# Six whole column tiles ahead of the seven-product pairs, and a row end in one pass over each row tile

## What was changed

The column stages take six tiles whole instead of four (`WHOLE = 6`), so each has one pair less, and the terms stand behind other tiles. At a row stage's eviction ScalarE squares each bank with a running sum, and VectorE multiplies each bank by the gain into Y; ScalarE's plain copies and VectorE's are gone. The row end then makes X = Y * s + X in one instruction for each row tile, and is cut into six portions that stand between chunks. The transposes in the middle are cut into two portions of four. X is loaded back in the second step (`x_at`) and not ahead of the stage's chunks (`begin`).

```diff
class RowsEnd:
     def __init__(self, k, name, Y, X, gain, XN, junk, norm, st):
-        self.k, self.name, self.Y, self.X, self.gain, self.XN, self.norm = k, name, Y, X, gain, XN, norm
-        self.stats = Stats(k, name, junk)
-        self.st = lambda kind, tp: k.stat(st + (8 if kind == "x" else 0) + 2 * tp, 2)
-    def seconds(self, tp):
-        return (tp - 1, tp) if self.norm and tp % 2 else ()
-    def scalar(self, e, tp, *ready):
-        e.wait_ge(*ready)
-        self.stats.scalar(e, ("y", tp), self.Y, (2 * tp, 2 * tp + 1), self.st("y", tp))
-        for q in self.seconds(tp):
-            e.wait_ge(("x", self.name, q))
-            self.stats.scalar(e, ("x", q), self.X, (2 * q, 2 * q + 1), self.st("x", q))
-    def vector(self, e, tp, *ready):
-        X, Y, st = self.X, self.Y, self.st("y", tp)
-        self.stats.vector(e, ("y", tp), st)
-        e.wait_ge(*ready)
+        self.k, self.name, self.Y, self.X, self.gain, self.XN, self.junk, self.norm, self.st = k, name, Y, X, gain, XN, junk, norm, st
+    def parts(self, half, cb, n=1):
+        at = self.st + 8 * half + 4 * cb
+        return self.k.ST[:, at:at + 4 * n]
+    def x_stat(self, tp):
+        return self.k.ST[:, self.st + 16 + 2 * tp:self.st + 18 + 2 * tp]
+    def square(self, e, cb, t, group):
+        e.wait_ge(("mm", group), ("squared", self.name, t - 1, cb) if t % 4 else None)
+        at = self.parts(t // 4, cb)[:, t % 4:t % 4 + 1]
+        e.op.activation(self.junk[:, 0:512], self.k.out(group), ACT.Square, accum_out=at).then_inc(
+            *e.event(self.name + "_act", ("squared", self.name, t, cb)))
+    def take(self, e, cb, t, group):
+        e.wait_ge(("squared", self.name, t, cb))
+        c = slice(512 * cb, 512 * cb + 512)
+        e.op.tensor_tensor(self.Y[:, t, c], self.k.out(group), self.gain[:, c], ALU.mult).then_inc(*e.event(self.name + "_dve", ("read", group)))
+    def sum(self, e, half):
+        e.wait_ge(("squared", self.name, 4 * half + 3, 0), ("squared", self.name, 4 * half + 3, 1))
+        y = self.parts(half, 0)
+        e.op.tensor_tensor(y, y, self.parts(half, 1), ALU.add).then_inc(*e.event(self.name + "_dve", ("sum", self.name, half)))
+    def root(self, e, half):
+        e.wait_ge(("sum", self.name, half))
+        y = self.parts(half, 0)
+        e.op.activation(y, y, ACT.Sqrt, scale=1.0 / 1024, bias=self.k.eps(0)).then_inc(*e.event(self.name + "_act", ("root", self.name, half)))
+    def rstd(self, e, half):
+        e.wait_ge(("root", self.name, half))
+        y = self.parts(half, 0)
+        e.op.reciprocal(y, y).then_inc(*e.event(self.name + "_dve", ("rstd", self.name, half)))
+    def add(self, e, tp, *ready):
+        half, X, Y = tp // 2, self.X, self.Y
+        e.wait_ge(("rstd", self.name, half), *ready)
+        for t in (2 * tp, 2 * tp + 1):
+            e.wait_ge(*[("read", g) for g in self.groups(t)])
+            s = self.parts(half, 0)[:, t % 4:t % 4 + 1]
+            e.op.scalar_tensor_tensor(X[:, t, :], Y[:, t, :], s, X[:, t, :], ALU.mult, ALU.add).then_inc(
+                *e.event(self.name + "_dve", ("x_row", self.name, t), *([("x", self.name, tp)] if t % 2 else [])))
+    def x_square(self, e, tp):
+        st = self.x_stat(tp)
         for m in range(2):
             t = 2 * tp + m
-            e.op.scalar_tensor_tensor(Y[:, t, :], Y[:, t, :], st[:, m:m + 1], self.gain, ALU.mult, ALU.mult).then_inc(
-                *e.event(self.name + "_dve", ("gained", self.name, t)))
-            e.wait_ge(("gained", self.name, t))
-            x = e.op.tensor_tensor(X[:, t, :], X[:, t, :], Y[:, t, :], ALU.add)
-            if m == 0:
-                x.then_inc(*e.event(self.name + "_dve", ("x_row", self.name, t)))
-            else:
-                x.then_inc(*e.event(self.name + "_dve", ("x", self.name, tp)))
-        for q in self.seconds(tp):
-            st = self.st("x", q)
-            self.stats.vector(e, ("x", q), st)
-            for m in range(2):
-                t = 2 * q + m
-                e.op.tensor_scalar(self.XN[:, t, :], X[:, t, :], st[:, m:m + 1], None, ALU.mult).then_inc(
-                    *e.event(self.name + "_dve", ("xn", self.name, t)))
+            e.wait_ge(("x_row", self.name, t), ("x_squared", self.name, t - 1) if t % 4 else ("squared", self.name, t + 3, 1))
+            e.op.activation(self.junk, self.X[:, t, :], ACT.Square, accum_out=st[:, m:m + 1]).then_inc(
+                *e.event(self.name + "_act", ("x_squared", self.name, t)))
+        e.wait_ge(("x_squared", self.name, t))
+        e.op.activation(st, st, ACT.Sqrt, scale=1.0 / 1024, bias=self.k.eps(0)).then_inc(*e.event(self.name + "_act", ("x_root", self.name, tp)))
+    def x_norm(self, e, tp):
+        st = self.x_stat(tp)
+        e.wait_ge(("x_root", self.name, tp))
+        e.op.reciprocal(st, st).then_inc(*e.event(self.name + "_dve", ("x_rstd", self.name, tp)))
+        e.wait_ge(("x_rstd", self.name, tp))
+        for m in range(2):
+            t = 2 * tp + m
+            e.wait_ge(("x_row", self.name, t))
+            e.op.tensor_scalar(self.XN[:, t, :], self.X[:, t, :], st[:, m:m + 1], None, ALU.mult).then_inc(
+                *e.event(self.name + "_dve", ("xn", self.name, t)))
+    PORTIONS = 6
+    def scalar(self, e, half, n):
+        if n == 0:
+            self.root(e, half)
+        if n in (2, 3) and self.norm:
+            self.x_square(e, 2 * half + n - 2)
+    def vector(self, e, half, n, x_in):
+        if n == 0:
+            self.sum(e, half)
+        elif n == 1:
+            self.rstd(e, half)
+            self.add(e, 2 * half, x_in(2 * half))
+        elif n == 2:
+            self.add(e, 2 * half + 1, x_in(2 * half + 1))
+        elif n in (3, 4) and self.norm:
+            self.x_norm(e, 2 * half + n - 3)
...
class Rows:  # __init__
-        self.marks = {(2, 0): 0, (2, 1): 1} if self.n < 8 else {(2, 1): 0, (2, 4): 1}
-        self.middle_at = (3, 2)
+        end.groups = lambda t: [(name, cb, t) for cb in range(2)]
+        self.marks = {(2, n): n for n in range(end.PORTIONS)} if self.n > 4 else {(2, 0): 0, (2, 1): 1, (2, 2): 2, (2, 3): 3, (3, 0): 4, (3, 1): 5}
+        self.middle_at = {(3, 2): 0, (3, 3): 1}
+        self.x_at = (1, 0) if self.n <= 4 else (1, 2)
...
-                if (i, p) == self.middle_at:
-                    middle(e)
+                if (i, p) in self.middle_at:
+                    middle(e, self.middle_at[i, p])
...
     def evict(self, e, i):
         e.wait_ge(self.free)
-        for j, group in enumerate(self.groups(*self.steps[i])):
-            if (j % 2 == 0) == (e is self.k.act):
-                _, cb, t = group
-                e.wait_ge(("mm", group))
-                copy(e, self.Y[:, t, cb * 512:(cb + 1) * 512], self.k.out(group)).then_inc(*e.event(f"{self.name}_{e.name}", ("read", group)))
+        for group in self.groups(*self.steps[i]):
+            _, cb, t = group
+            if e is self.k.act:
+                self.end.square(e, cb, t, group)
+            else:
+                self.end.take(e, cb, t, group)
     def scalar(self, e, middle):
         for i in range(4):
             for p in range(self.n):
                 self.stream.scalar(e, self.slot[i, p] + self.stream.SLOTS)
                 if (i, p) in self.marks:
-                    self.end.scalar(e, self.marks[i, p], self.ready(self.marks[i, p]))
-                if (i, p) == self.middle_at:
-                    middle(e)
+                    self.end.scalar(e, 0, self.marks[i, p])
+                if (i, p) in self.middle_at:
+                    middle(e, self.middle_at[i, p])
             self.evict(e, i)
         self.stream.scalar(e, self.upto + 8)
-        for tp in (2, 3):
-            self.end.scalar(e, tp, self.ready(tp))
+        for n in range(self.end.PORTIONS):
+            self.end.scalar(e, 1, n)
     def vector(self, e, middle, x_in):
         for i in range(4):
             for p in range(self.n):
                 self.stream.vector(e, self.slot[i, p] + self.stream.SLOTS)
                 if (i, p) in self.marks:
-                    tp = self.marks[i, p]
-                    self.end.vector(e, tp, self.ready(tp), x_in(tp))
-                if (i, p) == self.middle_at:
-                    middle(e)
+                    self.end.vector(e, 0, self.marks[i, p], x_in)
+                if (i, p) in self.middle_at:
+                    middle(e, self.middle_at[i, p])
             self.evict(e, i)
         self.stream.vector(e, self.upto + 8)
-        for tp in (2, 3):
-            self.end.vector(e, tp, self.ready(tp), x_in(tp))
-    def sync(self, e, begin=None):
+        for n in range(self.end.PORTIONS):
+            self.end.vector(e, 1, n, x_in)
+    def sync(self, e, x_back=None):
         self.stream.sync(e, self.at + 8)
-        if begin is not None:
-            begin(e)
         for i in range(4):
             for p in range(self.n):
                 self.stream.sync(e, self.slot[i, p] + self.stream.SLOTS + 4)
```

(74 more changed lines are left out.)

## The computation

```python
def rms_norm(x, g):                                   # rms_norm_2 is the same
    return x * lax.rsqrt(jnp.mean(x * x, axis=-1, keepdims=True) + NORM_EPS) * g

# first block (mod gives the gt, sh, sc vectors)
x = x + gt_m * rms_norm(y_lat, g_post_mix[l])        # y_lat = concat(...) @ w_out
h2 = modulate(rms_norm(x, g_pre_ffn[l]), sh_f, sc_f)
x = x + gt_f * rms_norm(swiglu(h2, w_gate[l], w_up[l], w_down[l]), g_post_ffn[l])
# second block
proj = rms_norm_2(x, pre_mix_g[l]) @ w_in[l]          # 42 column tiles of 128
...
x = x + rms_norm_2(merged @ w_out[l], post_mix_g[l])
hf = rms_norm_2(x, pre_ffn_g[l])
u = jnp.square(jax.nn.relu(hf @ w_up[l])) @ w_down[l]
x = x + rms_norm_2(u, post_ffn_g[l])
```

## Baseline

| what | value |
|---|---|
| time, median of 2 runs | 3612.84 us (3607.17 to 3618.52) |
| the profiled execution: its time, its span | 3614.48 us, 3612.7 us |
| busy: TensorE, VectorE, ScalarE | 3383.5 us (94%), 2011.1 us (56%), 1502.2 us (42%) |
| granted TensorE clock, mean | 0.957 |
| chain of waits: TensorE, VectorE, ScalarE, DMA, issue | 81%, 10%, 5%, 2%, 2% |
| read from and written to memory | 276.88 MB, 67.11 MB |

### Its profile

One profiled execution on the slowest core, in us unless ns is written; L12 is line 12 of the kernel. 1 busy time (PEld: TensorE's weight loads), 2 busy tenths in 40 slices (PEclk: granted clock), 3 DMA queues, 4 the chain that ended last, 5 costly groups with the idle time before them and its releaser, 6 DMA issues.

```text
span 3612.7 us, 42707 instructions
## 1 busy us (share of the span) xinstructions
PE 3383.5 (94%) x16718; PEld 2640.5 (73%) x16718; DVE 2011.1 (56%) x3332; ACT 1502.2 (42%) x2653; POOL 0.2 (0%) x4
## 2 busy tenths in 40 slices
PE   8977999898999998989998999898879989999998
PEld 7444666677888787878885678787864778887876
DVE  4325666567665546665554765655534475544554
ACT  2033555554333345533334544444321365544443
POOL 0000000000000000000000000000000000000000
PEclk9987999999999999999996999999989999999999
DMA  7310000232222455433333000000012423346664
GB/s 284 135 38 6 1 1 1 67 111 67 83 78 85 166 195 197 133 104 113 103 102 137 16 22 1 19 19 1 1 70 100 155 98 100 114 154 208 192 201 160
DMA packets 249016, 346.76 MB, mean 96 GB/s; under 512 B 11120, under 2 KB 140784, under 8 KB 245616
## 3 DMA queue, kind: packets, MB, share of 16 engines
q1 hardware_dynamic: 248816, 344.04, 28.7%
HBM read 276.88 MB, written 67.11 MB: 95 GB/s over the span
## 4 chain that ended last, share of the span: by engine, by line
PE 81%; DVE 10%; ACT 5%; DMA 2%; issue 2%; SPq 0%; DVEq 0%; ACTq 0%
PE ps L199 79%; DVE M L2615 1%; PE ps L1146 1%; ACT SQJ L261 1%; DMA wr<-in_w_down 1%; DVE wl L387 1%; DVE X L451 1%; DVE Yf L448 1%; ACT wh L363 1%; DMA wr<-hid 0%; DVE NM L1911 0%; ACT ffn_h L656 0%; ACT ffn_h_plain L647 0%; DVE ffn_h L662 0%; DVE QT L1929 0%
## 5 line engine op out<-in xcount | busy, mean ns | idle before, releaser
L387 DVE TENSOR_TENSOR wl<-wr,wh 128x512 fp32r<-128x512 f32 x785 | 512.4, 688 | 613.8 <-ACT wh L363 610.8
L363 ACT ACTIVATE wh<-wr 128x512 fp32r<-128x512 f32 x785 | 457.5, 623 | 688.7 <-PE ps L199 518.1
L199 PE MATMUL ps<-ffn_h,wh 128*128 128x512 f32 x2160 | 669.8, 391 | 24.4 <-ACT u L891 20.7
L199 PEld LDWEIGHTS ps<-ffn_h,wh 128*128 128x128 f32 x2160 | 407.1, 189 | 111.9 <-ACT u L891 21.5
L199 PE MATMUL ps<-ffn_h,wl 128*128 128x512 f32 x1080 | 421.8, 391 | 0.0
L199 PE MATMUL ps<-in_h,wh 128*128 128x512 f32 x1192 | 368.3, 390 | 11.1 <-ACT u L891 9.6
L199 PE MATMUL ps<-wh,wh 128*128 128x512 f32 x864 | 338.5, 392 | 18.7 <-DVE wl L387 18.7
L199 PE MATMUL ps<-wl,wh 128*128 128x512 f32 x864 | 337.8, 391 | 0.0
L199 PE MATMUL ps<-wh,wl 128*128 128x512 f32 x864 | 337.5, 391 | 0.0
L199 PE MATMUL ps<-M,M 128*128 128x128 f32 (+1 forms) x2176 | 297.4, 297 | 37.4 <-DVE ybT L2777 16.6
L199 PEld LDWEIGHTS ps<-M,M 128*128 128x128 f32 (+1 forms) x2176 | 278.2, 203 | 57.7 <-DVE ybT L2777 18.0
(11 more groups left out here) (343 smaller groups left out, 5087.9 us busy)
## 6 DMA issues: line engine op xcount, KB each, us to landing
wr<-hid SPq DMA_DIRECT2D x108, 512.0 KB, 3.9
wr<-in_w_down SPq DMA_DIRECT2D x108, 512.0 KB, 4.4
wr<-in_w_up SPq DMA_DIRECT2D x54, 512.0 KB, 5.4
hid<-ob SPq DMA_DIRECT2D x108, 256.0 KB, 2.3
wr<-in_w_in SPq DMA_DIRECT2D x42, 512.0 KB, 4.8
kept<-ob SPq DMA_DIRECT2D x84, 256.0 KB, 2.0
late<-in_w_ada SPq DMA_DIRECT2D x16, 1024.0 KB, 4.8
wr<-in_w_out SPq DMA_DIRECT2D x32, 512.0 KB, 4.0
```

The lines of the kernel that those rows point to most:

```text
L199: return e.op.matmul(out, left, right, start=start, stop=stop, skip_group_check=True)
L363: e.op.activation(self.rows(s)[0], src, ACT.Copy).then_inc(*e.event(self.name + "_act", ("w_high", self.name, s)))
L387: e.op.tensor_tensor(lo, src, hi.bitcast(F32), ALU.subtract).then_inc(*e.event(self.name + "_dve", ("w_low", self.name, s), *done))
```

## A guess before measuring

TensorE bounds the kernel, except for idle hand-overs from row to column stages and from column stages to down projections. 28 + 20 + 5 + 6 - 8 = 51 us saved gives about 3562 us, 8 times in 10 between 3542 and 3588.

## Timing with the edit

The kernel now needs 1.5% less time.

The changed kernel took 3560.8 to 3567.1 us where the kernel before took 3607 to 3625 us; the ratio is 0.9851, 95% interval 0.9829 to 0.9873. Executions in which the mixer between the two blocks, which the change doesn't touch, ran partly at 1.2 GHz (granted clock 0.50 from 2000 to 2200 us in the trace of one; four of ten of the kernel before, seven of eleven of the changed one, whose median over all is therefore 3674.83 us) are left out here and in the experiments, but for one kernel that is read by its stages.

A forecast was written before the change was run, and what follows sets the result against it.

The forecast's parts named there:

- Of 33.5 us of idle time between a row stage and its column stage 28 go: Row-to-column hand-overs: two more whole tiles put 22 us of matmuls ahead of the waiting product; 28 of 33.5 us go.
- The copy that the product waits for stands behind VectorE's row end and operand terms: Same hand-overs: ScalarE's copy of p1 stands behind VectorE's row end and operand terms, 30.2 us in three waits.
- Of 25.5 us of waiting at the down projections 20 go: Column stage to down projection: loading X in the second step, behind a stock of weights, saves 20 of 25.5 us.
- the prediction's contrary case: Terms stay late behind longer evictions, the 4 MB stall the second step, 8 us of matmuls are paid: about 3625 us.
- Short gaps, 6 us, a guess: TensorE's short gaps: spreading row end and transposes may save 6 us more, a guess.
- The last 18 us, 5 us less: Kernel's end: VectorE is busy 10.8 us, mostly two passes over four row tiles; half of it, 5 us, goes.
- 36 matmuls more, 8 us: Three column stages: 96 matmuls replace a pair of 84, 12 more in each, at 0.229 us each, 8 us of cost.

## Review

### Why the prediction was right, and which terms of it were not

The forecast was 3562 us with a range of 3542 to 3588; measured were 3561 to 3567. The cause is the one that was named, but that the sum came out so near is luck: one term that was 20 us too large stood against two that were too small or missing.

**The main cause: work for TensorE in place of waiting, and a row end that no longer stands before the weights.** Before, TensorE waited 10.96, 9.56 and 9.70 us for the copy of the first product in the three column stages; after, it doesn't wait there at all. With four whole tiles instead of six, and all else as changed, the waits came back at 9.57, 7.62 and 8.42 us and the kernel took 3583.7 us, some 20 us more than with six. Six whole tiles alone, in the kernel before, took 30.2 us off the row and column stages (2022.8 us before); the new row end alone, with the new evictions, the portions, the split transposes and the late load of X, which weren't tried apart, 28.6 us; both together 51.4 us, which are 43.3 us less idle time of TensorE, 5.0 us less tail behind its last matmul and 3.0 us less busy time.

Point by point:

- *Of 33.5 us of idle time between a row stage and its column stage 28 go, because 96 matmuls, 22 us, then stand ahead of the product that waits.* Right: the three waits, 30.2 us, went; new waits of 2.35, 1.50 and 1.50 us for the banks of the last eviction came, where there had been 0.79 us each.
- *The copy that the product waits for stands behind VectorE's row end and operand terms.* Half right: behind the terms, hardly behind the row end. In the kernel before, the row end of the first such stage ended at 806.1 us, and TensorE reached the transposes of the operand's second half at 806.90 without waiting for it. With the new row end and four whole tiles VectorE got through early and then stood idle for 7.24 us, because these transposes stand behind three whole tiles in TensorE's order; the waits shrank by 1.3 to 1.9 us only. What is left of them is the chain that begins at the transposes (high parts on ScalarE, low parts and terms on VectorE, in turn). More work for TensorE behind the transposes covered it; a shorter chain wasn't tried.
- *Of 25.5 us of waiting at the down projections 20 go, once X is loaded behind a stock of weights.* This step failed. 12.6 and 12.95 us were the lengths of two DMA pieces in the chain of waits; TensorE stood idle for 3.33 and 4.20 us of that, as it still had chunks in hand. After the change the same gaps are 4.70 and 4.88 us, now in the second step, where the prediction's contrary case had put such a stall. With the load of X put back ahead of the chunks the kernel took 3557.7 and 3559.1 us, so the move gained nothing.
- *Short gaps, 6 us, a guess.* Too small. The old row end in the down projections left gaps of 1.90, 5.72, 0.62 and 2.96 us, and the transposes and their copies 1.31, 2.45, 1.02 and 0.58 us, 16.6 us in all, and they are gone; less 3.0 us for the longer evictions that is 13.6 us.
- *The last 18 us, 5 us less.* 5.0 us: from 16.7 to 11.7 us behind the last matmul.
- *36 matmuls more, 8 us.* At 0.229 us each they are 8.2 us, but the busy time of TensorE in these stages fell all the same, by 3.0 us. So some 11 us came from matmuls and transposes that took less time, and the forecast had no term for that. More than half of it is the clock, as the windows of the kernel before around the second of its long waits show (columns: busy PE, PEld, DVE, ACT, POOL with counts, clock, DMA share, GB/s):

```profile
1549.00:1559.00 10.00, 0.44 (x3) 0.02 (x2) 9.81 (x17) 7.12 (x13) 0.00 (x0) 0.63 0.14 53
1559.00:1562.00 3.00, 3.00 (x7) 2.40 (x8) 2.30 (x5) 1.08 (x3) 0.00 (x0) 0.52 0.59 173
1562.00:1565.00 3.00, 3.00 (x15) 2.46 (x14) 1.45 (x3) 1.67 (x4) 0.00 (x0) 1.00 0.50 144
```

While TensorE waits, its clock falls from 2.4 to 1.2 GHz; the first 3 us behind the wait hold 7 matmuls, the next 3 us 15. A wait costs its own length and then some matmuls at half speed. The Trainium skill has the clock's side of it (TensorE: Matmul & The Clock Gate, Part 1, What's actually happening): throttled is the default state, and activity releases it. The trace agrees, with 0.52 and then 1.00 as the granted clock behind the wait.

TensorE's busy time times the missing share of its clock, added up over windows of 1 us in these stages, is 15.5 us before and 9.3 us after, an estimate of 6 us for the clock; the three long waits had 1.4 to 3.1 us each of it. The 192 transposes took 26.3 us before and 22.4 us after; of these 3.9 us some 1.4 are the clock again (16 of them took 3.47 us at 0.60). The last 2 to 3 of the 11 us stay open.

The sum with the measured terms: 30.2 - 2.0 (X) + 13.6 + 5.0 - 8.2 + 11.2 = 49.8 us, of 51.4 us measured; the rest is gaps too short for the list. So the 20 us that the move of X didn't bring were made up for by 11 us of shorter busy time and 8 us more of short gaps; nothing in the forecast made them cancel.

### What to carry to other kernels

When an engine waits for a chain on other engines, look for what that chain starts from before shortening one link: here a shorter row end became 7.24 us of VectorE's idle time, and two tiles of independent work placed ahead of the wait removed it, at 8 us of extra matmuls for 30 us of waiting. The length of a DMA piece in a chain of waits isn't idle time of the engine that matters: read the gap from that engine's own timeline first. And price a long wait of TensorE with the matmuls at half clock behind it, here 1.4 to 3.1 us for waits of 10 us.

### What the runs showed of the hardware

The clock's fall doesn't go by the length of one gap alone. In the kernel before it stayed at 2.4 GHz over a gap of 3.33 us (granted clock 1.00 in every 2 us window around it) and fell over one of 2.45 us that came right behind transposes (0.60 and 0.55 in the two windows behind it); in the changed kernel it fell behind one of 2.35 us. What in the work ahead of the gap decides wasn't tried.

The load of 4 MB cost TensorE 3.33 and 4.20, 4.70 and 4.88, 3.39 and 4.96 us in the kernel before, the changed one and the changed one with the load put back ahead of the chunks.
